# The last expert's down weights split one step sooner, with the hidden block transposed inside the down product before it

### What does this kernel compute?

```python
def expert_block(args):
    x_blk, e = args
    return (jax.nn.silu(x_blk @ w_gate[e]) * (x_blk @ w_up[e])) @ w_down[e]
...
h = h + hierarchical_moe(rms_norm(h, norm_ffn[i]), ...)
h = h + per_layer_embedding(h, p[i], norm_ple[i], w_ple_gate[i], w_ple_proj[i])
```

### Which lines change?

In step E-1 ScalarE and VectorE, behind their other splits, also split the two down units of expert 31 and split its hidden block into a new buffer `h_last` (high and low part). TensorE transposes that hidden block between the two halves of expert 30's down product. Step E then holds only expert 31's down product, from `h_last`, into banks 0 and 1, and its copy to `y`. TensorE no longer waits there for the copy of expert 30's result. `h_last` lies where the buffers `xf` and `hf` of the blocks beyond the first 32 lie.

```diff
--- before.py
+++ after.py
@@ -1050,6 +1050,7 @@
                 self.hh = a("hh", [P, F], F32R)
                 self.hl = a("hl", [P, F], F32R)
                 self.y = a("y", [P, 2, D])
+                self.h_last = nc.alloc_sbuf_tensor_at(tag + "h_last", [P, 2, F], F32R, offset=a.at)
                 self.xf = a("xf", [P, D])
                 self.hf = a("hf", [P, F])
                 self.ovi = a("ovi", [P, 2], I32)
@@ -1416,6 +1417,15 @@
                 def hs(k):
                     return self.hh[:, k * P:(k + 1) * P], self.hl[:, k * P:(k + 1) * P]
 
+                def last(k):
+                    return tuple(self.h_last[:, n, k * P:(k + 1) * P] for n in range(2))
+
+                def h_transpose(e):
+                    pe.wait_ge(*self.s_hm(e))
+                    for q in range(F // P):
+                        ins = pe.transpose(bank(4)[:, q * P:(q + 1) * P], self.hm[:, q::F // P], ident[:])
+                    ins.then_inc(self.s_htr.sem, 1)
+
                 def step(e, r):
                     if r < E:
                         pe.wait_ge(*self.s_xl(e + 1))
@@ -1423,11 +1433,8 @@
                             pe.wait_ge(*self.s_sg(e))
                         for half in range(2):
                             self.product(pe, bank(2), xs(r), e, r, "g", half, half == 0, half == 1)
-                    if r >= 1:
-                        pe.wait_ge(*self.s_hm(e))
-                        for q in range(F // P):
-                            ins = pe.transpose(bank(4)[:, q * P:(q + 1) * P], self.hm[:, q::F // P], ident[:])
-                        ins.then_inc(self.s_htr.sem, 1)
+                    if 1 <= r < E:
+                        h_transpose(e)
                     if r + 1 < E:
                         self.x_transpose(pe, e + 1, r + 1)
                     if r < E:
@@ -1435,13 +1442,20 @@
                             self.product(pe, bank(3), xs(r), e, r, "u", half, half == 0, half == 1)
                     if r >= 1:
                         pe.wait_ge(*self.s_hl(e))
-                        if not isinstance(e, int) or e >= 2:
+                        if r < E and (not isinstance(e, int) or e >= 2):
                             pe.wait_ge(*self.s_ya(e - 1))
                         for half in range(2):
-                            self.product(pe, bank(5, 2), hs, e - 1, r - 1, "d", half, half == 0, half == 1)
+                            self.product(pe, self.y_bank(r), hs if r < E else last, e - 1, r - 1, "d", half, half == 0,
+                                         half == 1)
+                            if r == E - 1 and half == 0:
+                                h_transpose(E)
 
                 self.x_transpose(pe, 0, 0)
                 self.over_loop(pe, step)
+
+            def y_bank(self, r):
+
+                return bank(5 if r < E else 0, 2)
 
             def used(self, e, what):
 
@@ -1455,29 +1469,34 @@
                     act.activation(self.xh[:, r % 2, :], bank(0, 2), ACT.Copy).then_inc(self.s_xh.sem, 1)
 
                 def step(e, r):
-                    if r >= 1:
+                    if 1 <= r < E:
                         self.split(act, e - 1, r - 1, "d", 0)
                     if r < E:
                         act.wait_ge(*self.s_use(self.used(e, "g")))
                         if not isinstance(e, int) or e >= 1:
                             act.wait_ge(*self.s_hm(e))
                         act.activation(self.sg[:], bank(2), ACT.Silu).then_inc(self.s_sg.sem, 1)
-                    if r >= 1:
+                    if 1 <= r < E:
                         act.wait_ge(*self.s_htr(e))
                         act.activation(self.hh[:], bank(4), ACT.Copy).then_inc(self.s_hh.sem, 1)
                     if r + 1 < E:
                         x_hi(e + 1, r + 1)
-                    if r >= 1:
+                    if 1 <= r < E:
                         self.split(act, e - 1, r - 1, "d", 1)
                     if r + 1 < E:
                         for half in range(2):
                             self.split(act, e + 1, r + 1, "g", half)
                         self.split(act, e + 1, r + 1, "u", 0)
+                    if r == E - 1:
+                        for half in range(2):
+                            self.split(act, E - 1, E - 1, "d", half)
+                        act.wait_ge(*self.s_htr(E))
+                        act.activation(self.h_last[:, 0, :], bank(4), ACT.Copy).then_inc(self.s_hh.sem, 1)
                     if r >= 1:
                         act.wait_ge(*self.s_use(self.used(e - 1, "d")))
                         if not isinstance(e, int) or e >= 3:
                             act.wait_ge(*self.s_yst[(r - 1) % 2](self.stored(e - 3, r - 3)))
-                        act.activation(self.y[:, (r - 1) % 2, :], bank(5, 2), ACT.Copy).then_inc(self.s_ya.sem, 1)
+                        act.activation(self.y[:, (r - 1) % 2, :], self.y_bank(r), ACT.Copy).then_inc(self.s_ya.sem, 1)
                     if r + 1 < E:
                         self.split(act, e + 1, r + 1, "u", 1)
 
@@ -1523,6 +1542,12 @@
                         self.split(dve, e + 1, r + 1, "g", 1)
                         for half in range(2):
                             self.split(dve, e + 1, r + 1, "u", half)
+                    if r == E - 1:
+                        for half in range(2):
+                            self.split(dve, E - 1, E - 1, "d", half)
+                        dve.wait_ge(*self.s_hh(E))
+                        dve.tensor_tensor(self.h_last[:, 1, :], bank(4), self.h_last[:, 0, :].bitcast(F32),
+                                          ALU.subtract).then_inc(self.s_hl.sem, 1)
 
                 for half in range(2):
                     self.split(dve, 0, 0, "g", half)
```

### What did one profiled run look like?

The page is one execution under the profiler, slowest core; times in us unless marked ns, Lnnn a source line. Parts: engine busy times, 40 slices in busy tenths (PEclk is TensorE's granted clock), DMA queues, the critical chain, the costliest instruction groups (busy, mean ns, idle before and its releaser), DMA issues.

```text
span 2579.6 us, 28968 instructions
## 1 busy us (share of the span) xinstructions
PE 2389.9 (93%) x10524; PEld 1794.9 (70%) x10524; DVE 1595.9 (62%) x1406; ACT 1312.5 (51%) x1333; POOL 300.7 (12%) x210
## 2 busy tenths in 40 slices
PE   6999899989959999999989899979499999999897
PEld 3344366667648888888857687767288888888666
DVE  4041255552378888888956523343598888888664
ACT  2100033332247787787853333312287787877643
POOL 0000000000002122222113000000112221221130
PEclk9999999989969999999999899989799999999999
DMA  3100000200449999999961232201599999999721
GB/s 149 49 25 12 0 8 7 79 1 1 160 162 380 385 383 386 387 389 383 382 240 49 106 114 66 66 11 69 185 367 384 389 383 386 386 382 384 269 103 74
DMA packets 142115, 524.93 MB, mean 203 GB/s; under 512 B 18368, under 2 KB 19648, under 8 KB 137696
## 3 DMA queue, kind: packets, MB, share of 16 engines
q1 hardware_dynamic: 123616, 490.42, 50.2%
q0 software_dynamic: 18432, 33.60, 3.4%
HBM read 511.36 MB, written 46.14 MB: 216 GB/s over the span
## 4 chain that ended last, share of the span: by engine, by line
PE 89%; DVE 6%; ACT 2%; issue 1%; DMA 1%; SPq 0%; DVEq 0%; ACTq 0%; POOLq 0%
PE banks L1406 14%; PE banks L1407 14%; PE banks L1408 14%; PE banks L603 10%; PE banks L1964 7%; PE banks L447 5%; PE banks L449 5%; PE banks L448 5%; PE banks L578 3%; PE banks L838 2%; PE banks L1385 2%; PE banks L1730 2%; PE banks L873 2%; PE banks L858 1%; PE banks L1429 1%
## 5 line engine op out<-in xcount | busy, mean ns | idle before, releaser
L1372 DVE TENSOR_TENSOR m__lo<-ring,m__hi 128x2048 fp32r<-128x2048 f32 x384 | 863.1, 2287 | 134.4 <-ACT m__hi L1369 134.2
L1369 ACT ACTIVATE m__hi<-ring 128x2048 fp32r<-128x2048 f32 x384 | 721.0, 1911 | 123.4 <-PE banks L1408 84.0
L1406 PE MATMUL banks<-m__hi,m__xh 128*128 128x512 f32 x1024 | 406.6, 397 | 5.0 <-DVE m__xl L1501 4.7
L1408 PE MATMUL banks<-m__hi,m__xl 128*128 128x512 f32 x1024 | 400.9, 392 | 0.0
L1407 PE MATMUL banks<-m__lo,m__xh 128*128 128x512 f32 x1024 | 400.6, 391 | 0.0
L603 PE MATMUL banks<-mix_xt,ring 128*128 128x512 f32 (+1 forms) x576 | 248.7, 593 | 1.6 <-ACT mix_xt L306 0.8
L1406 PEld LDWEIGHTS banks<-m__hi,m__xh 128*128 128x128 f32 x1024 | 193.7, 189 | 45.4 <-DVE m__xl L1501 5.5
L1408 PEld LDWEIGHTS banks<-m__hi,m__xl 128*128 128x128 f32 x1024 | 193.2, 189 | 40.7
L1407 PEld LDWEIGHTS banks<-m__lo,m__xh 128*128 128x128 f32 x1024 | 193.6, 189 | 38.4
L1406 PE MATMUL banks<-m__hi,m__hh 128*128 128x512 f32 x512 | 201.7, 394 | 10.7 <-DVE m__hl L1508 10.7
L603 PEld LDWEIGHTS banks<-mix_xt,ring 128*128 128x128 f32 (+1 forms) x576 | 106.4, 186 | 143.2 <-issue 142.1
(11 more groups left out here) (285 smaller groups left out, 3702.6 us busy)
## 6 DMA issues: line engine op xcount, KB each, us to landing
ring<-w_gate SPq DMA_DIRECT2D x128, 1024.0 KB, 9.6
ring<-w_up SPq DMA_DIRECT2D x128, 1024.0 KB, 11.2
ring<-w_down SPq DMA_DIRECT2D x128, 1024.0 KB, 9.8
p_rows<-y_dram SPq DMA_DIRECT2D x16, 1024.0 KB, 5.5
ring<-w_in_o SPq DMA_DIRECT2D x16, 1024.0 KB, 5.1
xn_dram<-m_r_xn SPq DMA_DIRECT2D x16, 512.0 KB, 2.6
ring<-w_ple_gate SPq DMA_DIRECT2D x8, 1024.0 KB, 6.6
ring<-w_in_e SPq DMA_DIRECT2D x10, 768.0 KB, 5.8
```

The source lines that it names most:

```text
L1369: eng.activation(self.hi[:, slot, :], src, ACT.Copy).then_inc(self.s_hi.sem, 1)
L1372: eng.tensor_tensor(self.lo[:, slot, :], src, self.hi[:, slot, :].bitcast(F32), ALU.subtract)\
L1406: pe.matmul(o, xhk, wh_, start=st, stop=False)
L1408: ins = pe.matmul(o, xlk, wh_, start=False, stop=en)
```

### How fast was the old version?

| | |
|---|---|
| time, median of 3 runs | 2580.36 us (2578.51 to 2581.18) |
| the profiled execution: time, span | 2581.33 us, 2579.6 us |
| granted TensorE clock, mean | 0.965 of full speed |
| busy share: TensorE, VectorE, ScalarE | 93%, 62%, 51% |
| chain that ended last: TensorE, VectorE, ScalarE | 89%, 6%, 2% |
| split of a unit: high part (L1369), low part (L1372), mean | 1911 ns, 2287 ns |
| four transposes of a hidden block (L1429), in the chain | 0.47 us |
| projections behind the experts (L1730), in the chain, each layer | 27.72 us |
| the wait at L1406 for `hl` (L1508) at the end of layer 0's experts | 5.4 us |

### What happened to the run time?

The edit saved 0.56% of the run time.

| | before | changed |
|---|---|---|
| time, median | 2580.06 us (4 runs) | 2565.72 us (4 runs, 2564.36 to 2566.40) |
| ratio, 95% interval | | 0.9944 [0.9927, 0.9961] |
| profiled execution: time, span | 2581.33, 2579.6 us | 2566.40, 2564.6 us |
| granted TensorE clock, mean | 0.965 | 0.966 |

The change takes 14.3 us off. Timed again beside another set of runs of the kernel before, it took 2565.14 us against 2579.71: 14.6 us less, ratio 0.9943 [0.9930, 0.9957].

The account below looks back on a forecast made before the run. TensorE's wait on other engines and the half-clock product behind it bound the stretch; 0.47 + 0.1 + 5.6 = 6.2 us replaces 14.4 and 13.9, saving 8.2 and 7.7, 15.9 us in all: 2564.5 us, range 2561 to 2570.

Parts of the forecast that it names:

- What bounds the kernel there: Behind expert 30's down product, TensorE stands waiting for a copy of y, ScalarE's split and VectorE's low parts; 14.4 and 13.9 us.
- The splits fit under expert 30's product: In layer 0 VectorE's two splits and low part end at 1310.05, TensorE arrives at 1310.1; wait shrinks to 0 to 0.3 us.
- The slow product was a matter of the clock: Expert 31's down product, 14 matmuls in 6 us at 0.50 behind the wait, should take 5.6 us without a pause.
- The size at the place: Behind expert 30's product: 6.2 us in place of 14.4 and 13.9, so 8.2 and 7.7 us less, 15.9 together.
- The whole of it shifts to the end: Copy of y, scatter, projections and gate behind the last product shift by the whole gain in both layers: 15.9 us less.
- a small loss from weight loads or the next product's splits: At the shortened stretch, weight loads or the next product's splits might come up against it; a little lost, no size given.
- a low clock further on: Projections behind, 27.7 us long, run at half clock in both layers: costs 55 us, about 2620 us; slower given 0.02.

Follow-up runs that it names:

- shared banks: Changed kernel with expert 31's result in banks 5 and 6 again, so TensorE waits for the copy of expert 30's result: 2566.23 us, ratio to the kernel before 0.9942.
- hidden block late: Changed kernel with expert 31's hidden block put back behind expert 30's down product, its early splits kept: 2568.87 us, ratio to the kernel before 0.9950.

### Why was the prediction right, and where it missed?

**The main cause.** The kernel is 14.3 us faster because TensorE no longer stands idle ahead of the last expert's down product, in either layer. At that place the two layers take 8.33 and 7.79 us less. About 5.5 us of each are the wait itself, which was one chain of a copy, a weight split on ScalarE, its low part on VectorE and the low part of the hidden block. The other 2.8 and 2.3 us are the half clock that the wait left behind. With the two splits alone put back behind the copy, the kernel took 2579.19 us, as before the change (ratio 0.9998 [0.9988, 1.0007]); so the early splits are what the gain cannot do without.

**What bounds the kernel there: right.** The prediction read the stretch as a wait that goes through other engines, between two dense stretches of TensorE, 14.4 and 13.9 us from the end of expert 30's product to the end of expert 31's. With those engines' work moved ahead, the last product follows expert 30's at once and takes 5.57 us in layer 0.

**The splits fit under expert 30's product: right, to 0.2 us.** It reckoned that VectorE, with two splits of 2.29 us and the hidden block's 0.61 us, would be ready about when TensorE arrives. In the trace VectorE ends 0.24 us ahead and TensorE does not wait. The margin is thin: with the hidden block's transposes and copies put back behind expert 30's product, each layer takes 2.0 us more, and with the result of expert 31 in the same banks as that of expert 30, so that its copy has to be waited for, 1.33 us more.

**The slow product was a matter of the clock: right.** The prediction took the half clock (14 matmuls in 6 us at 0.50, 1.2 GHz) for a consequence of the wait. With 22 matmuls that nobody reads put into the wait of the kernel before, TensorE was busy through it, the last product ran at 1.00 and the kernel took 2576.23 us, ratio 0.9983 [0.9973, 0.9992]. The Trainium skill, "TensorE: Matmul & The Clock Gate", Part 1, says of the clock that "the default state is throttled, and activity releases the throttle"; the trace agrees, since work that was useless but kept the engine active kept the clock at 1.00.

**The size at the place: right.** 15.9 us were forecast, 16.1 came (8.33 + 7.79).

**The whole of it shifts to the end: wrong, by 1.8 us.** The prediction said that all that follows "should shift by the whole of it". It moved less: 0.9 us came back in the transposes and first products of layer 0's gate, where the granted clock over 9 us was 0.71 in place of 0.84, 1.0 us in layer 1's mixing, the part of the layer ahead of its experts, where it was 0.50 over 6 us in place of 0.78, and 0.1 us before layer 1's gate; 0.3 us were won elsewhere. Both stretches hold short waits that the change does not touch. A second profile of the changed kernel has both losses again, within 0.1 us. The prediction had expected a small loss from weight loads or the next product's splits, and the last product shows none (5.57 us, with 5.6 forecast). It named a low clock further on as the way to a slower kernel, in the projections, at 55 us; the projections take 27.72 us before and after, and the loss that came was small and elsewhere. What decides where the clock falls in such a stretch stays open: kernels that differ only in a microsecond or two ahead of it lost 0.9 us or nothing in layer 0. This is most of why the measured 2565.72 us lie 1.2 us above the forecast of 2564.5, inside its range.

### What carries over to other kernels?

Where the last step of a software pipeline has no neighbour's work to hide its operand preparation, prepare its operands one step earlier, and move the whole chain: with the splits left late, an early hidden block was worth nothing here. Price a wait of TensorE together with the slow matmuls behind it; here the 5.5 us of wait cost 8.3 and 7.8 us. Expect an end to end gain to differ from the local one by a microsecond or two in a kernel with many short waits, and judge small edits by the distance between two events around them, since an edit worth 2.7 us locally could not be seen in the medians here.

### What did the runs show of the hardware that was not expected?

- Matmuls whose result nobody reads made the kernel 4.2 us faster, by keeping the clock up through a wait that stayed 5.8 us long.
- Pauses of 1.2 us (shared banks) and 2.3 us (hidden block late, with its four transposes at the start) between expert 30's product and the last one left the granted clock at 1.00 behind them; those of 5.3 us (the splits put back) and 5.8 us (the kernel before, again with the transposes in it) were each followed, in layer 0, by 14 matmuls in 6 us at 0.50.
- A shorter pause was followed by a low clock too. In layer 1's mixing of the kernel before TensorE waited 1.96 us between two groups of 16 transposes of 128 columns; within the second group the granted clock fell, and it was 0.50 from 1568 to 1570 us.
- The clock's fall behind an unchanged wait of 3.6 us depended on the program: from the last copy of the experts' results to the first sigmoid of layer 0's gate it was 44.1 to 44.2 us in five of the kernels, and 45.11 and 45.04 us in the two profiles of the changed one.
